# Eleven of 53 weight slabs cast from f32 in every tile of a hybrid decoder layer, without a bf16 copy

### What does this kernel compute?

```python
def mixer_block(xn, mem_k, mem_v, ...):
    sc_b, sc_c, sc_x, z, xbc, dt_raw, q, gates = split(xn @ w_in)
    y_a = (sc_b * conv3(sc_c * sc_x)) @ w_sc_out                 # A: gated convolution
    xs, bm, cm = split(silu(conv4(xbc) + ssm_conv_b))
    y_b = group_rmsnorm(ssd(xs, dt, a, bm, cm) * silu(z)) @ w_ssm_out   # B: state-space scan
    y_c = softmax(q @ mem_k / 16) @ mem_v @ w_attn_o             # C: attention to 256 memory tokens
    g_a, g_b, g_c = split(sigmoid(gates))
    return (g_a * y_a + g_b * y_b + g_c * y_c) @ w_merge_o

def swiglu(xn, w_gate, w_up, w_down):
    return (silu(xn @ w_gate) * (xn @ w_up)) @ w_down

x = x + mixer_block(rmsnorm(x), ...)      # d_model 1024, one layer
x = x + swiglu(rmsnorm(x))                # hidden size 2816
y = rmsnorm(x)                            # for the prompt and for the sample group, same weights
```

### What does the change do?

`DIRECT` names eleven slabs: `OB` 1, 3, 5, 7, `gu` 1, 3, 5, 7, 9 and the second part of each half of `d`. They have no store in tile 0, and in tiles 1 to 3 GpSimd loads them with a cast from `wpk`, in its own program order at the step two slabs ahead, where SyncE loaded them from the scratch. The other 42 slabs are as before. That is 4 x 0.75 + 5 x 1 + 2 x 0.875 = 9.75 MB in bf16 a tile.

```diff
-NCAST = len(MEM_SLABS) + len(TILE_SLABS)
+DIRECT = [("OB", c) for c in (1, 3, 5, 7)] + [("gu", f) for f in (1, 3, 5, 7, 9)] + [("d", 0, 1), ("d", 1, 1)]
+
+def is_cast(i):
+    t, name = LOADS[i]
+    return t in ("mem", 0) or name in DIRECT
+
+def is_stored(i):
+    t, name = LOADS[i]
+    return t == 0 and name not in DIRECT
...
     def loaded(i):
-        sem = ("w_cl%d" if i < NCAST else "w_ld%d") % (i % NSLOT)
-        return S(sem), 16 * sum(1 for k in range(i % NSLOT, i + 1, NSLOT) if (k < NCAST) == (i < NCAST))
+        sem = ("w_cl%d" if is_cast(i) else "w_ld%d") % (i % NSLOT)
+        return S(sem), 16 * sum(1 for k in range(i % NSLOT, i + 1, NSLOT) if is_cast(k) == is_cast(i))
...
                 i = LOAD_NO[slab] + NSLOT - 1          # GpSimd's program
-                if i < NCAST:
+                if i < len(LOADS) and is_cast(i):
                     cast_load(i)
...
     def stored(i, slot):
-        return sum(1 for k in range(i + 1) if LOADS[k][0] == 0 and k % NSLOT == slot)
+        return sum(1 for k in range(i + 1) if is_stored(k) and k % NSLOT == slot)
...
                 i = LOAD_NO[slab]                      # SyncE's program
-                if slab[0] == 0:
+                if is_stored(i):
                     store_slab(i)
-                if NCAST <= i + NSLOT - 1 < len(LOADS):
-                    load_slab(i + NSLOT - 1)
+                i += NSLOT - 1
+                if i < len(LOADS) and not is_cast(i):
+                    load_slab(i)
```

### Where does the old version spend its time?

The page is one execution under the profiler, slowest core; times in us unless marked ns, Lnnn a source line. Parts: engine busy times, 40 slices in busy tenths (PEclk is TensorE's granted clock), DMA queues, the critical chain, the costliest instruction groups (busy, mean ns, idle before and its releaser), DMA issues.

```text
span 2360.1 us, 36838 instructions; the slowest of 8 cores (2346.3 to 2360.1 us)
## 1 busy us (share of the span) xinstructions
PE 1935.2 (82%) x12066; PEld 933.8 (40%) x12066; DVE 974.2 (41%) x2139; ACT 905.9 (38%) x2029; POOL 398.0 (17%) x514
## 2 busy tenths in 40 slices
PE   3698857868789974787999986688999986689897
PEld 2354423323334442343444443343344443344453
DVE  3233646312214265643326266553335245552312
ACT  2343554202306454522326444431345545441211
POOL 0001323100000132301211133221120043120000
PEclk9899979988999996998999997899999998799999
DMA  7768645899994442355666353257565322125332
GB/s 169 175 155 184 152 115 123 213 216 227 212 234 150 134 117 63 101 188 195 233 217 207 112 136 90 55 148 265 190 241 181 121 94 89 37 85 171 122 139 86
DMA packets 65049, 362.32 MB, mean 154 GB/s; under 512 B 7344, under 2 KB 8880, under 8 KB 37712
## 3 DMA queue, kind: packets, MB, share of 16 engines
q1 hardware_dynamic: 44960, 252.40, 31.0%
q0 software_dynamic: 19904, 107.55, 23.4%
HBM read 351.44 MB, written 82.93 MB: 184 GB/s over the span
## 4 chain that ended last, share of the span: by engine, by line
PE 61%; DMA 13%; ACT 9%; issue 8%; DVE 8%; POOL 1%; DVEq 0%; SPq 0%; ACTq 0%; POOLq 0%
PE ps L630 28%; PE ps L908 5%; DMA WR<-wpk 5%; PE ps L719 4%; PE ps L858 4%; PE ps L875 3%; PE ps L701 3%; DMA wsc<-WR 3%; ACT Ltt L1194 3%; DMA MCt<-nrm_bc 2%; DVE yb L1377 2%; ACT ynbt L1069 1%; PE ps L635 1%; DMA cons<-consts 1%; PE ps L885 1%
## 5 line engine op out<-in xcount | busy, mean ns | idle before, releaser
L630 PE MATMUL ps<-G,WR 128*128 128x512 bf16 (+1 forms) x4032 | 949.2, 386 | 43.0 <-DMA WR<-wpk 25.9
L630 PEld LDWEIGHTS ps<-G,WR 128*128 128x128 bf16 x4032 | 384.6, 99 | 484.9 <-issue 99.0
L1377 DVE TENSOR_TENSOR MCt<-Ltt,MCt 128x512 bf16<-128x512 bf16 x128 | 111.9, 875 | 198.3 <-ACT Ltt L1194 198.2
L1194 ACT ACTIVATE Ltt<-ps,nbi 128x128 bf16<-128x128 f32 x512 | 146.5, 373 | 115.7 <-PE ps L747 114.0
L908 PE MATMUL ps<-WR,HB 128*128 128x512 bf16 x704 | 158.8, 386 | 14.0 <-DMA WR<-wpk 12.1
L1377 DVE TENSOR_TENSOR HB<-sA,ps 128x512 bf16<-128x512 f32 x88 | 60.5, 687 | 264.0 <-PE ps L630 211.8
L1383 DVE SCALAR_TENSOR_TENSOR sA<-sA,ps 128x512 f32<-128x512 f32 x96 | 65.9, 687 | 218.9 <-PE ps L875 139.4
L1298 ACT ACTIVATE sA<-ps 128x512 f32<-128x512 f32 x88 | 52.6, 597 | 200.8 <-PE ps L630 200.7
L858 PE MATMUL ps<-G,WR 128*128 128x512 bf16 x512 | 128.3, 396 | 0.9 <-DVE X L1383 0.9
L781 PE MATMUL ps<-cstb,ynbt 128*128 128x128 bf16 x256 | 26.3, 229 | 110.7 <-ACT ynbt L1069 110.7
L875 PE MATMUL ps<-YN,WR 128*128 128x512 bf16 x512 | 116.9, 382 | 0.0
(11 more groups left out here) (249 smaller groups left out, 2720.6 us busy)
## 6 DMA issues: line engine op xcount, KB each, us to landing
WR<-wsc SPq DMA_DIRECT2D x105, 1024.0 KB, 5.5
WR<-wpk POOLq DMA_DIRECT2D x39, 1024.0 KB, 11.8
WR<-wsc SPq DMA_DIRECT2D x48, 768.0 KB, 4.9
wsc<-WR SPq DMA_DIRECT2D x35, 1024.0 KB, 11.0
WR<-wpk POOLq DMA_DIRECT2D x16, 768.0 KB, 10.2
wsc<-WR SPq DMA_DIRECT2D x16, 768.0 KB, 8.1
G<-st_ssmT POOLq DMA_DIRECT2D x11, 1024.0 KB, 7.9
sssmT<-G POOLq DMA_DIRECT2D x11, 1024.0 KB, 6.7
```

The source lines that it names most:

```text
L630: ins = pe.eng.matmul(bank[:, 0:cn], w3[:, k, c0:c0 + 128], G1[:, k, 0:cn], start=k == 0, stop=k == 7)
L1194: ins = act.eng.activation(out=Lt[n % 3][:, hh, :], in_=BANK[step][:, hh * 128:(hh + 1) * 128], func=AF.Exp, bias=nbi[:, h0 + hh:h0 + hh + 1])
L1377: return dve.eng.tensor_tensor(out=out, in0=in0, in1=in1, op=op)
```

### How long did it take before?

| what | value |
|---|---|
| median of three runs | 2505.46 us (2368.98, 2505.46, 2618.74) |
| profiled execution | 2361.66 us, span of its slowest core 2360.1 us |
| PE, VectorE, ScalarE, GpSimd busy | 82%, 41%, 38%, 17% |
| granted TensorE clock, mean | 0.926 to 0.932 |
| DMA queue of SyncE (q1), of GpSimd (q0) | 252.40 MB, 31.0%; 107.55 MB, 23.4% of 16 engines' span |
| HBM read, written | 351.44 MB, 82.93 MB |

### Faster or slower?

New time over old: 0.9937, so faster.

The kernel takes 2352.67 us, median of six runs (2348.87 to 2358.72). The kernel before, six runs with those ahead of the prediction, takes 2369.43 us. The ratio is 0.9937, 95% interval 0.9917 to 0.9957: 0.6%, about 15 us, faster. (Some executions are disturbed and take longer, here up to 2619 us; two of the three times of before ahead of the prediction were such, and every ratio is of undisturbed runs alone.)

A forecast was written before the change was run, and what follows sets the result against it. TensorE was taken to bound the kernel nearly everywhere, but DMA in the second half of tile 0. A gain of 27 us less 15 us of new waits gave net 12 us faster: likeliest 2493 us, range 2345 to 2610 us.

The forecast's parts named there:

- the start: Whole kernel: 12 us subtracted from 2505.46 us, the median of three runs of the kernel before, giving 2493 us.
- The gain: Second half of tile 0: 9.75 MB not stored save 27 us of DMA time, nearly all from 49 us of waits.
- The prices: DMA time per MB: 2.8 us plain from tile 2's FFN, about 6.3 us for a cast from tile 0's FFN.
- The cost: New TensorE waits in tiles 1 to 3: 6 us in each of tiles 1 and 2, 3 us in tile 3, 15 us.
- engines with almost no slack: OB, FFN and down of tiles 1 and 2: 34 us more DMA time a tile, against 37 us free.
- the 0.76 of one FFN window: In tile 2's FFN, 273 GB/s fill 0.76 of the engines; 0.24 taken as free in OB, FFN and down.
- The strongest other side: Tiles 1 to 3: 33 casts land 3 us late behind GpSimd's work, net 70 us slower; over 2% slower, 0.16.

### Why was the prediction near in its sum and wrong in its start?

**The main cause.** The change makes the kernel about 15 us faster (ratio 0.9937) because 9.75 MB fewer are stored in tile 0, where the 16 DMA engines are 0.99 busy; part of that is given back in tiles 1 and 2. With the eleven stores left out and nothing else changed the kernel took 2343.86 us (ratio 0.9898, some 24 us). With stores of the same bytes put back from a constant buffer, for which no slot waits, it took 2370.52 us (ratio 1.0045), and the stages from OB to down of tile 0, 252 us before and 229 after, took 248 us again, no less than the 247 us with the stores that slots do wait for. So the bytes set the time of those stages, not the chain of cast, store and next cast through a slot.

**The step that failed: the start.** The prediction subtracted 12 us from 2505.46 us and gave 2493 us as the likeliest. That median was of three runs (2368.98, 2505.46 and 2618.74 us), and the profiled execution, on whose rows every term rested, took 2361.66 us. The kernel before has a median of 2369.43 us over six runs, and of 2362.53 us over 28 runs beside the first experiments. 12 us off the first is 2357 us, and the change measured 2352.67 us. The profiled execution's time stood beside the median and should have been the start. As it was, 2493 us lies 124 us above what the kernel before takes, and so names a slower kernel; only the wide range, 2345 to 2610 us, held the time.

**The gain, right in kind and a little too large.** 27 us of DMA time was forecast, nearly all of it out of 49 us of waits. (Its 9.75 MB are counted by 1024 KB and its price by GB/s; in one unit it is 10.2 MB and 29 us.) The eleven stores left out alone gave some 24 us. The stages from OB to down of tile 0 went from 253 to 229 us (means of the eight cores), and the waits for casts there gave 17 of these 24 us, from 47.8 to 30.6 us. The rest was not in the forecast: TensorE's busy time for the same matmuls went from 193.2 to 186.7 us, at a mean granted clock of 0.90 before and 0.92 after (51.6 and 36.7 us at the lower of its two levels, 1.2 GHz).

**The prices, right.** 2.8 us per MB for a plain transfer and 6.3 for a cast were read from two windows; the queues' bytes and shares of before and after give 3.0 and 6.3 us.

**The cost, forecast too large, and part of it came for another reason.** 6 us in each of tiles 1 and 2 and 3 us in tile 3, 15 us in all, were forecast, from engines with almost no slack. The casts alone, with all stores kept, made the kernel 0.3% slower, 4 to 11 us, and 24 us of gain less 15 us leave 9 us. The one profiled execution of the change, the longest of its six, lost 7, 8 and 0 us; with the same program in tiles 1 to 3, the execution with all stores kept lost 6, 2 and 0 us, and that with the bytes put back 7, 4 and 0 us. So a gain 3 us too large and a cost some 6 us too large offset in part, and that 12 us net came as near to 15 us as it did is partly luck.
- In the OB stage the reason holds: TensorE waits 2.0 and 2.5 us (means of the cores) for the new casts, and OB of tiles 1 and 2 grew from 42.4 and 41.7 to 45.3 and 46.6 us. Before and after the change, the first 20 us of OB in tile 1 on the slowest core (columns: length, busy time of the five engines, TensorE's clock, DMA share, GB/s):

```profile
1040.00:1060.00 20.00, 18.68 (x89) 8.35 (x87) 5.11 (x10) 2.95 (x6) 0.02 (x1) 1.00 0.96 328
```

```profile
1021.00:1041.00 20.00, 19.53 (x92) 8.75 (x90) 5.66 (x12) 2.83 (x6) 2.12 (x4) 1.00 1.00 278
```

  The engines were nearly full there already, with two 1 MB state loads; the forecast had taken the 0.76 of one FFN window for OB, FFN and down alike. The cast that comes late, that of `OB` 5, is waited for after these 20 us. Here are the 14 us that end with the wait (second line), and the same stretch of OB before the change (first line):

```profile
1054.20:1068.20 14.00, 12.77 (x60) 5.82 (x61) 4.91 (x10) 2.13 (x5) 0.00 (x0) 1.00 0.61 208
```

```profile
1035.50:1049.50 14.00, 11.16 (x52) 4.76 (x51) 4.86 (x10) 1.64 (x4) 1.06 (x2) 1.00 1.02 277
```

  The state loads put ahead of the casts gave 49.6 and 49.8 us; issued by SyncE instead of GpSimd, and so ahead of a cast too, 48.0 and 48.5 us.
- In the FFN it does not hold. Before and after the change, the gu stage of tile 1 on the slowest core:

```profile
1105.00:1203.00 98.00, 91.11 (x476) 39.24 (x474) 39.46 (x58) 43.41 (x58) 25.55 (x30) 0.97 0.67 228
```

```profile
1086.00:1188.00 102.00, 91.26 (x480) 39.47 (x477) 42.73 (x58) 43.40 (x58) 32.58 (x38) 0.95 0.75 200
```

  The casts fit, 0.75 busy. The stage lost 4 us in tile 1 (1 us in tile 2) because GpSimd takes its work in program order: the wait of one cast held its state decays back for 17.74 us, into the norm behind the merge, where VectorE's operation took 5.06 us for 1.28 and TensorE waited 4.19 us. With the decays put ahead of that cast, the mean wait of the cores fell from 4.2 us to 0.7 and 1.4 us in the two tiles, bytes unchanged; before the change it was 0.4 and 2.0 us, so tile 2 had half of it already. The gu stage of tile 1, 101.8 us in the change, took 99.6 us so, and 97.8 us, as before, with the state loads moved too. The prediction had looked at GpSimd's order only as a way in which casts come late, not as a way in which the cast's wait makes other work late.
- Tile 3, with no states to stream, lost nothing: 0.49 busy in its window, for 0.35, and its OB stage takes 46.0 us before and after.

**The strongest other side did not come.** Casts landing 3 us late each in all three tiles, 70 us slower, was given for it. After the change no stage of tiles 1 to 3 but OB of tiles 1 and 2 shows a wait of TensorE for a cast slab, on any of the eight cores.

**Open.** The timed runs do not tell the change (0.9937) from the two versions of it with the decays moved ahead (0.9916 and 0.9913). Why OB of tile 2 lost 4.9 us in the change and 1.3 and 1.7 us with all stores kept and with the bytes put back, where tile 2's program is the same, was not settled. Nor is the merge of tile 2 explained: it took 17.5 us before and 20.4 in the change, but 20.3 with only the stores left out and 17.6 with the casts and all stores, so the casts are not what lengthened it. The stores put back went in packets half as large, and what that costs by itself was not tried. No run tells whether the engines themselves or the memory behind them set the pace where they are 0.99 busy.

### What carries over to other kernels?

Price a copy that is kept for reuse by where its bytes flow: a store into full DMA engines costs most of its engine time (here 24 us of some 30), and reading the dearer source three times costs little where the engines have room. When a transfer moves to another engine's program, look at what stands behind its wait there, and at what that work will then run beside. Look at the busy share of each stretch that gets more bytes, not at that of one window for all. Start a forecast from the time of the execution whose rows carry the sum, and ask first why a median lies 6% above it.

### What did the runs show of the hardware?

A VectorE operation with two inputs in SBUF (128x1024, f32 in, bf16 out) took 1.28 us alone and 5.06 us when it started 0.08 us behind four GpSimd multiplications of 4.04 us in all. It ends 1.1 us after them: it looks as if it stood still until they were done. The Trainium skill, "SBUF — State Buffer", says in its section "Who interferes with whom" that a VectorE instruction with two SBUF inputs contends with a GpSimd instruction that reads SBUF, and in its section "Summary: rules for kernel authors" that the second one to issue is blocked until the first has finished. The trace agrees, and shows 3.8 us lost to a run of four GpSimd instructions, not to one.

By the time of its packets a cast load cost the 16 engines 6.3 us per MB written, against 3.0 us for a plain bf16 transfer, about twice. It also reads twice the bytes: with 30.68 MB more written by casts in place of plain loads, the bytes read from HBM grew from 351.44 to 382.12 MB.
